# Combine stage of a decoder layer: the running sum of a tile held in PSUM instead of SBUF

**Profiler page.** How to read it: one execution, slowest core, us unless ns; L and a number is a source line. 1 busy time by engine, 2 the same in 40 slices (tenths; PEclk the granted TensorE clock), 3 DMA queues, 4 the chain that set the end, 5 groups by cost and what they waited for, 6 DMA issues and landing times. The chain is left out here.

```text
span 2643.3 us, 34911 instructions
## 1 busy us (share of the span) xinstructions
PE 2207.0 (83%) x11980; PEld 1889.2 (71%) x11981; DVE 1387.3 (52%) x1537; ACT 1232.6 (47%) x1453; POOL 889.9 (34%) x645
## 2 busy tenths in 40 slices
PE   2599999997899999995999389999998898899700
PEld 2488888885777777774888378888887787788600
DVE  7411222222788888885665644444444545534288
ACT  3211110000788888883343055555655656655332
POOL 4200000000666666660111033342343434333276
PEclk8799999998999999997999589999999999999955
DMA  5344331112533333302332266675777878766585
GB/s 222 104 122 123 105 97 46 40 40 62 151 73 72 73 72 73 72 9 84 113 116 81 104 238 244 252 261 221 263 268 276 314 270 317 261 244 247 225 295 185
DMA packets 177259, 425.30 MB, mean 161 GB/s; under 512 B 10144, under 2 KB 42912, under 8 KB 173088
## 3 DMA queue, kind: packets, MB, share of 16 engines
q1 hardware_dynamic: 151232, 333.50, 37.8%
q0 software_dynamic: 15408, 56.11, 6.6%
q10 hardware_dynamic: 10544, 34.74, 3.3%
HBM read 332.03 MB, written 92.27 MB: 161 GB/s over the span
## 5 line engine op out<-in xcount | busy, mean ns | idle before, releaser
L479 PE MATMUL p_proj_ps<-h_tr,p_w_hi 128*128 128x512 f32 x1536 | 476.4, 391 | 11.8 <-DVE p_w_lo L363 11.8
L1411 DVE TENSOR_TENSOR e_w_lo<-w_raw,e_w_hi 128x2048 fp32r<-128x2048 f32 x128 | 308.7, 2454 | 294.8 <-ACT e_w_hi L1372 294.8
L625 POOL TENSOR_TENSOR a_share<-a_share,a_left 128x512 f32<-128x512 f32 (+2 forms) x320 | 331.7, 1041 | 209.8 <-DVE a_left L690 201.2
L1372 ACT CAST e_w_hi<-w_raw 128x2048 fp32r<-128x2048 f32 x192 | 356.0, 1907 | 91.3 <-PEq L74 54.6
L1346 POOL TENSOR_TENSOR e_w_lo<-w_raw,e_w_hi 128x2048 fp32r<-128x2048 f32 x64 | 300.0, 4711 | 230.1 <-ACT e_w_hi L1372 230.1
L479 PEld LDWEIGHTS p_proj_ps<-h_tr,p_w_hi 128*128 128x128 f32 x1536 | 288.7, 189 | 71.9 <-issue 12.4
L479 PE MATMUL p_proj_ps<-h_tr,p_w_lo 128*128 128x512 f32 x768 | 299.9, 391 | 0.0
L1462 PE MATMUL e_half_ps<-e_w_hi,e_tok_tr 128*128 128x256 f32 x1536 | 280.2, 281 | 0.0
L1462 PE MATMUL e_out_ps<-e_w_hi,e_hid_tr 128*128 128x512 f32 x768 | 265.7, 418 | 0.0
L690 DVE TENSOR_TENSOR_SCAN a_left<-a_keep,a_left,a_zero_ps 128x513 f32<-128x513 f32 x192 | 239.9, 1270 | 26.4 <-ACT a_keep L671 26.4
L1462 PE MATMUL e_gate_ps<-e_w_hi,e_tok_tr 128*128 128x512 f32 x768 | 250.7, 398 | 2.4 <-DVE e_tok_tr L1416 2.4
(11 more groups left out here) (217 smaller groups left out, 3989.3 us busy)
## 6 DMA issues: line engine op xcount, KB each, us to landing
w_raw<-w_gate_in SPq DMA_DIRECT2D x32, 2048.0 KB, 10.3
w_raw<-w_up_in SPq DMA_DIRECT2D x32, 2048.0 KB, 11.5
w_raw<-w_down_in SPq DMA_DIRECT2D x32, 2048.0 KB, 8.6
y_scratch<-e_result ACTq DMA_DIRECT2D x48, 512.0 KB, 7.6
qk_scratch<-p_qk_out SPq DMA_DIRECT2D x32, 512.0 KB, 3.7
p_w_raw<-w_in_in POOLq DMA_DIRECT2D x25, 512.0 KB, 4.8
n_rows<-x_in SPq DMA_DIRECT2D x4, 2048.0 KB, 16.9
h_scratch<-n_rows SPq DMA_DIRECT2D x16, 512.0 KB, 2.6
```

What stands on the lines that cost most here:

```text
L479: last = pe.matmul(proj_ps[tg][:], w[parity][:, k, :], h[:, k, tg * BANK:(tg + 1) * BANK], start=n == 0, stop=n == len(terms) - 1)
L625: pool.tensor_tensor(share_now, share_now, left[n % E_BUFS][:, i, after], ALU.mult).then_inc(weighted, 1)
L1372: act.copy(part(hi[w], h), part(raw[w], h)).then_inc(hi_ready[w], 1)
L1411: dve.tensor_tensor(part(lo[w], h), part(raw[w], h), part(hi[w], h).bitcast(F32), ALU.subtract).then_inc(lo_ready[w], 1)
```

**Old kernel.**

| what | value |
|---|---|
| time, median of 3 runs | 2642.3 us (2641.52 to 2643.3) |
| the profiled execution: time, span | 2644.83 us, 2643.3 us |
| combine: first issue to the end of the span | 2501.76 to 2643.3 us |
| first and last start of the additions (L1593) | 2514.8 and 2623.7 us |
| DVE, POOL, ACT busy of 20 us, 2560 to 2580 us | 18.88, 17.72, 6.97 us |
| DMA share and rate in the same 20 us | 0.82, 277 GB/s |
| DMA share and rate, 2510 to 2520 us | 1.03, 411 GB/s |
| one POOL slot at 2564.20 us: number copies, pause, gather issue, pause, gather issue, shift | 1.31, 0.81, 0.98, 0.30, 1.71, 2.56 us |
| the same operations at 2508.69 us: number copies, pause, gather issue, pause, gather issue | 0.31, 0.81, 0.96, 0.30, 0.94 us |

**Reference program.**

```python
yb = lax.map(expert_block, (xb, blk_e)).reshape(rows, d)
out = jnp.zeros((t + 1, d), h.dtype).at[buf_t].add(yb * buf_w[:, None].astype(h.dtype))
ffn = out[:t]                              # per token: w0 * y0 + w1 * y1
...
h = layer_norm(DEEPNORM_ALPHA * h + ffn, ln_ffn_g[l], ln_ffn_b[l])
```

**Modification.** Four PSUM tensors of two banks each, `sum_ps`, take the place of `rows` for the running sum: the scaled residual is written there, the additions and the normalisation work there in place, the statistics read there, and the multiplication by the gain reads there and writes `rows` in SBUF. Loading, the shift and the store still use `rows`. As the PSUM tensors are a ring of four, the scaling of tile t waits for the gain of tile t-4; the semaphore `gained` starts at four for this, and the shift's wait is raised by four.

```diff
@@ -1504,6 +1504,7 @@
         rows = m.sb("c_rows", [P, TILES, D])
         picked_id = [[m.sb(f"c_picked_id{i}_{k}", [P, 1], I32) for k in range(TOP_K)] for i in range(ring)]
         y = [[m.sb(f"c_y{i}_{k}", [P, D]) for k in range(TOP_K)] for i in range(ring)]
+        sum_ps = [m.ps(f"c_sum_ps{i}", [P, D]) for i in range(ring)]
         stats = [m.sb(f"c_stats{i}", [P, 2, 6]) for i in range(ring)]
         moments = [m.sb(f"c_moments{i}", [P, 2]) for i in range(ring)]
         rstd = [m.sb(f"c_rstd{i}", [P, 1]) for i in range(ring)]
@@ -1548,7 +1549,7 @@
                                                 ).then_inc(y_landed[b], 16)
 
                 def add_shift(t, b, use):
-                    pool.wait_ge(gained, t + 1)
+                    pool.wait_ge(gained, t + ring + 1)
                     pool.tensor_tensor(rows[:, t, :], rows[:, t, :], shift[:], ALU.add).then_inc(shifted, 1)
 
                 skewed(pool, (0, gather), (4, add_shift), ring=ring)
@@ -1565,8 +1566,9 @@
 
                 def scale_residual(t, b, use):
                     act.wait_ge(h_landed[b], 16 * use + 16)
+                    act.wait_ge(gained, t + 1)
                     act.sem_inc(passed[1], 1)
-                    act.mul(rows[:, t, :], rows[:, t, :], ALPHA).then_inc(res_scaled, 1)
+                    act.mul(sum_ps[b][:], rows[:, t, :], ALPHA).then_inc(res_scaled, 1)
 
                 def square_root(t, b, use):
                     act.wait_ge(moments_ready, t + 1)
@@ -1575,7 +1577,7 @@
                 def normalise(t, b, use):
                     act.wait_ge(offset_ready, t + 1)
                     act.sem_inc(passed[2], 1)
-                    act.activation(rows[:, t, :], rows[:, t, :], ACT.Identity, scale=rstd[b][:], bias=offset[b][:]
+                    act.activation(sum_ps[b][:], sum_ps[b][:], ACT.Identity, scale=rstd[b][:], bias=offset[b][:]
                                    ).then_inc(scaled, 1)
 
                 skewed(act, (ring, scale_residual), (0, load), (ring + 2, normalise), (ring + 1, square_root),
@@ -1584,18 +1586,19 @@
             @block.vector
             def _(dve):
                 dve.sem_inc(y_added, ring * TOP_K)
+                dve.sem_inc(gained, ring)
                 dve.wait_ge(params_landed, 32)
 
                 def add(t, b, use):
                     dve.wait_ge(res_scaled, t + 1)
                     dve.wait_ge(y_landed[b], 32 * use + 32)
                     for k in range(TOP_K):
-                        dve.scalar_tensor_tensor(rows[:, t, :], y[b][k][:], weight[k][:, bass.ds(t, 1)], rows[:, t, :],
+                        dve.scalar_tensor_tensor(sum_ps[b][:], y[b][k][:], weight[k][:, bass.ds(t, 1)], sum_ps[b][:],
                                                  ALU.mult, ALU.add).then_inc(y_added, 1)
                         dve.wait_ge(y_added, TOP_K * (t + ring) + k + 1)
                     dve.sem_inc(half_stats, 1)
                     for n in range(2):
-                        dve.bn_stats(stats[b][:, n, :], rows[:, t, n * BANK:(n + 1) * BANK]).then_inc(half_stats, 1)
+                        dve.bn_stats(stats[b][:, n, :], sum_ps[b][:, n * BANK:(n + 1) * BANK]).then_inc(half_stats, 1)
 
                 def aggregate(t, b, use):
                     dve.wait_ge(half_stats, 4 * t + 3)
@@ -1611,7 +1614,7 @@
 
                 def apply_gain(t, b, use):
                     dve.wait_ge(scaled, t + 1)
-                    dve.tensor_tensor(rows[:, t, :], rows[:, t, :], gain[:], ALU.mult).then_inc(gained, 1)
+                    dve.tensor_tensor(rows[:, t, :], sum_ps[b][:], gain[:], ALU.mult).then_inc(gained, 1)
 
                 skewed(dve, (0, add), (0, aggregate), (1, centre), (2, apply_gain), ring=ring)
```

**After the run.** The edit saved 0.86% of the run time.

With the change the kernel takes 2618.3 us (median of 5 runs, 2616.82 to 2621.98) against 2642.2 us before (median of 5, 2639.84 to 2643.3): ratio 0.9914, 95% interval 0.9903 to 0.9924, or 23.9 us less. The forecast was 2619.5 us.

A forecast was written before the change was run, and what follows sets the result against it. DVE was taken to bound combine's steady part, at 7.68 us a slot. Twelve slots at 6.0 us save 20 us, the last tile's additions 1.9 and gain about 1: 23 us off 2642.3, or 2619.5 us, between 2614.5 and 2628.

The forecast's parts named there:

- The step from another stage: Input normalisation: a two-SBUF product takes 2.62 us beside POOL's shift, a subtraction reading PSUM 1.21 us; so additions return to about 2.60 us.
- The price that no row showed: Combine's additions: DVE writing a wide PSUM result, which no profile row showed; only a little was allowed on top of 2.60 us.
- the way to a slower kernel that the prediction named: Combine's additions reading and writing PSUM take 2.6 us each: slot 8.3 us or more, whole near 2652 us; slower: chance 0.03.
- The size of the slot: Combine's twelve steady slots: 6.0 us each instead of 7.68, from a slot without delay of 5.67 us; saves 20 us.
- a little for writing PSUM: Combine's pair of additions: about 2.60 us plus a small unquantified extra for PSUM writes.
- some waits for gathered rows: Combine's slots while residuals load: DMA share 0.82 of 7.68 us would be 1.05 of 6 us, so some slots may wait.
- the next bound: POOL in a combine slot: gathers and a shift of 2.35 to 2.56 us give 5.7 to 5.9 us undisturbed.
- The tail: End of combine: the last tile's additions save about 1.9 us more, its gain about 1 us.
- The new wait: Scaling in combine waits for the gain four tiles back, which ends two slots early; claimed to cost nothing.
- The sum: Whole kernel: 20 us from twelve slots, about 1.9 and 1 us from the last tile; 23 us off 2642.3.

**Why the prediction was right.**

- **The cause.** Before the change, VectorE's two additions per tile read an expert row and the running sum, both from SBUF, while GpSimd added the shift to another tile in SBUF. The second addition could not do its work until the shift was over (it took 3.15 us and ended 1.08 us after the shift), so the pair took 4.56 us where 2.60 to 2.69 us are needed. With the sum in PSUM the pair takes 2.69 us with the shift still running beside it, and the slot falls from 7.68 to 6.09 us. With the shift left out of the old kernel the pair takes 2.69 us in SBUF too, and the whole 2612.9 us: PSUM itself makes the additions no faster. The Trainium skill, SBUF — State Buffer, "Who interferes with whom", says that a DVE instruction with two SBUF inputs contends with a GpSimd instruction that reads SBUF, that the ports they share are an exclusive lock, and that the order of issue decides who blocks. With that the traces agree: with only the first addition given two SBUF inputs, it took 3.39 us when it started 0.07 us behind the shift (2.35 us), and 1.28 us when it started 0.28 us ahead, with the shift at 3.20 us.
- **The step from another stage.** The prediction said that only VectorE operations with two SBUF inputs are held. It took this from the input normalisation, another stage of the same kernel: there a subtraction with one input in PSUM ran beside a shift at 1.21 us and a product of two SBUF tensors took 2.62 us. The subtraction had begun ahead of the shift, so it would not have been held in any case; what the rows did show is that the shift was not held by it either (2.35 us, against 2.34 us undisturbed). The rule carried over, also for an operation that starts second: the last gain, with one input in PSUM, starts 0.12 us behind a shift and takes 1.22 us. The price that no row showed, VectorE writing 1024 columns to PSUM, is nil: 1286 ns for one such addition against 1284 ns for one in SBUF that nothing disturbs. So the way to a slower kernel that the prediction named, additions of 2.6 us each in PSUM, did not occur.
- **The size of the slot.** Forecast 6.0 us, measured 6.09. The forecast stood on a slot with all of VectorE's work and no delay, 5.67 us, and allowed 0.33 us more, which it did not split: a little for writing PSUM, GpSimd's own 5.7 to 5.9 us, and some waits for gathered rows. Measured are 5.87 us of VectorE work and 0.22 us of waits, three of them. GpSimd, which the prediction named as the next bound, is not one yet: with its pauses it needs 5.68 us a slot, and in ten of the slots it waits 0.19 us or more for the gain. The step that missed is the little for writing PSUM. With the shift left out and the sums in SBUF the slot takes 5.84 us too, with a pair of 2.69 us for tiles 4 to 15, whose VectorE work is a loop in the program, and of 2.60 us for the tiles ahead, which are written out. In PSUM the written-out pair of tile 3 also takes 2.60 us, with the shift beside it, and its slot 5.68 us (2528.66 to 2534.34). So the 0.2 us on top of 5.67 belong to the loop and not to PSUM.
- **The tail.** Forecast 2.9 us less, measured 3.0 (21.05 to 18.05). The last additions are no longer held, 1.8 to 1.9 us. The last gain takes 1.22 us instead of 3.23, of which 1.2 us reach the end, as the last shift now waits for the shift before it; the prediction said about 1 us.
- **The new wait.** The scaling of a residual now waits for the gain four tiles back, which the prediction said would cost nothing. Put alone into the old kernel, the new waits gave 2645.1 us, ratio 1.0011 (1.0001 to 1.002). Nothing is gained by them, and whether they cost a microsecond or two stays open.
- **The sum.** About 20 + 2.9 us were forecast from slots and tail; 19.1 + 3.0 us were measured in the traces, 0.5 us was lost ahead of the slots, and the medians differ by 23.9 us. That the forecast of 2619.5 us came within 1.2 us of the median is in part luck: the unsplit 0.33 us a slot stood for 0.42 us of another make-up, and the executions of the changed kernel alone spread over 5 us.

Most of it is the additions' doing. With the gain given back its two SBUF inputs and the additions left in PSUM, the kernel took 2623.2 us, so roughly three quarters of the saving stay. With the second addition alone given back two SBUF inputs it took 2631.6 us, although that addition still wrote PSUM and the first, which now wrote SBUF, kept its 1.28 us.

**What to carry to other kernels.**

Where a VectorE operation on two tensors takes about the length of a GpSimd operation longer than it should, look in the timeline for the GpSimd operation inside it; if the end of the one follows the end of the other, it is held, not slow. Then one of its two inputs in PSUM freed both engines here, with the output in PSUM (additions) as with the output in SBUF (gain, and an addition that took 1.28 us beside the shift). Move first the operations that run beside GpSimd's long ones: the additions were worth about 19 us, the gain about 5. The four pairs of PSUM banks for it were free here since TensorE has nothing to do in this stage.

**What the runs showed of the hardware.**

- A tiny operation is held as well. The offset of a tile, one element per partition with two inputs in SBUF, takes 0.16 us alone and 1.87 us behind a shift, until the shift is over.
- GpSimd's small steps are held as well. Beside additions in SBUF its two copies of 128 x 1 row numbers take 1.31 us, alone 0.31 us; the issue of an indirect gather takes 1.75 us when it starts 0.28 us behind a gain with two SBUF inputs, and 0.94 us behind one that reads PSUM. That the issue is held because it reads its list of row numbers from SBUF is a guess; it was not tried.
- ScalarE is slightly faster in PSUM: the normalisation in place takes 1.18 us there against 1.24 us in SBUF, the scaling into PSUM 1.02 against 1.04 us. VectorE's statistics of 512 columns take 689 ns from PSUM and 686 ns from SBUF.
- The DMA engines are close to being the next limit. While residuals were still loading, 2540 to 2560 us, their share was 0.97 at 349 GB/s in the changed kernel and 0.98 at 352 GB/s in the old one without the shift, against 0.77 at 275 GB/s before.
